# The last tile's order of embedding and gate groups, its sums of squares and stores, and a buffer for each carried state

**Profiler page.** The page is one execution under the profiler, slowest core; times in us unless marked ns, Lnnn a source line. Parts: engine busy times, 40 slices in busy tenths (PEclk is TensorE's granted clock), DMA queues, the critical chain, the costliest instruction groups (busy, mean ns, idle before and its releaser), DMA issues.

```text
span 756.8 us, 12655 instructions; the slowest of 8 cores (751.8 to 756.8 us)
## 1 busy us (share of the span) xinstructions
PE 727.7 (96%) x4022; PEld 400.4 (53%) x4022; DVE 502.1 (66%) x870; ACT 317.7 (42%) x536; POOL 222.5 (29%) x242
## 2 busy tenths in 40 slices
PE   4889999999899999999999999999999999999994
PEld 2345555555455555555555555555555555555552
DVE  3578677887465666566566576666766766677644
ACT  3446526443672112112212236734534634845364
POOL 3437342751020000000000020223823643361644
PEclk9999999999999999999999999999999999999998
DMA  9996000025429334443233333333574893387502
GB/s 168 212 182 220 22 1 2 1 38 98 93 36 165 72 56 70 79 76 58 56 56 58 56 60 73 72 77 56 136 134 77 139 215 63 56 171 154 147 1 91
DMA packets 13825, 68.04 MB, mean 90 GB/s; under 512 B 1728, under 2 KB 3904, under 8 KB 8512
## 3 DMA queue, kind: packets, MB, share of 16 engines
q0 software_dynamic: 8064, 49.96, 37.9%
q1 hardware_dynamic: 5696, 17.27, 6.6%
HBM read 108.59 MB, written 8.59 MB: 155 GB/s over the span
## 4 chain that ended last, share of the span: by engine, by line
PE 90%; DMA 6%; issue 1%; ACT 1%; DVE 1%; POOL 1%; POOLq 0%; SPq 0%; DVEq 0%; ACTq 0%
PE ps L811 29%; PE ps L799 29%; PE ps L686 13%; PE ps L773 7%; PE ps L828 7%; DMA arena<-xt 3%; PE ps L821 2%; PE ps L613 1%; DMA arena<-w_in 1%; DMA st_p<-arena 1%; PE ps L600 1%; PE ps L760 0%; ACT arena L514 0%; POOL arena L577 0%; POOL arena L644 0%
## 5 line engine op out<-in xcount | busy, mean ns | idle before, releaser
L767 DVE TENSOR_TENSOR arena<-arena,ps 128x416 f32<-128x416 f32 x360 | 210.0, 586 | 45.4 <-PE ps L773 11.2
L811 PE MATMUL ps<-arena 128*128 128x416 bf16 x1280 | 236.3, 339 | 0.0
L799 PE MATMUL ps<-arena 128*128 128x416 bf16 x1280 | 233.4, 341 | 2.0 <-DVE arena L802 2.0
L799 PEld LDWEIGHTS ps<-arena 128*128 128x128 bf16 x1280 | 125.6, 98 | 105.2 <-issue 7.7
L804 ACT ACTIVATE arena<-arena 128x416 bf16<-128x416 f32 x160 | 86.5, 547 | 223.4 <-DVE arena L802 223.0
L811 PEld LDWEIGHTS ps<-arena 128*128 128x128 bf16 x1280 | 125.2, 98 | 100.5 <-issue 1.2
L802 DVE SCALAR_TENSOR_TENSOR arena<-ps,arena 128x416 f32<-128x416 f32 x160 | 94.1, 590 | 104.8 <-PE ps L799 93.7
L686 PE MATMUL ps<-arena 128*128 128x416 bf16 (+1 forms) x640 | 125.4, 347 | 6.5 <-DMA arena<-w_in 3.8
L686 PEld LDWEIGHTS ps<-arena 128*128 128x128 bf16 x640 | 63.3, 99 | 62.0 <-issue 14.1
L561 POOL TENSOR_TENSOR arena<-arena 128x416 f32<-128x416 f32 (+1 forms) x47 | 67.0, 1434 | 92.4 <-DVE arena L561 58.9
L514 ACT ACTIVATE arena<-arena 128x416 bf16<-128x416 f32 (+1 forms) x120 | 71.1, 635 | 15.7 <-PE ps L811 5.7
(11 more groups left out here) (76 smaller groups left out, 445.4 us busy)
## 6 DMA issues: line engine op xcount, KB each, us to landing
arena<-w_up POOLq DMA_DIRECT2D x19, 1024.0 KB, 9.3
arena<-w_down POOLq DMA_DIRECT2D x19, 1024.0 KB, 8.9
yt<-arena SPq DMA_DIRECT2D x19, 416.0 KB, 5.8
arena<-xt SPq DMA_DIRECT2D x8, 832.0 KB, 8.3
arena<-w_in POOLq DMA_DIRECT2D x8, 512.0 KB, 19.8
arena<-w_out POOLq DMA_DIRECT2D x2, 1024.0 KB, 42.0
arena<-w_gate POOLq DMA_DIRECT2D x1, 2048.0 KB, 18.0
arena<-xt SPq DMA_DIRECT2D x4, 432.0 KB, 7.4
```

What stands on the lines that cost most here:

```text
L767: pg.op("dve", lambda e: e.tensor_tensor(out=xs(t, d), in0=xs(t, d), in1=PS[b][:, 0:TS[t]], op=ALU.add), c_dve(TS[t]), reads=[("ps", b), ( ...
L799: pg.op("pe", [lambda e, k=k: e.matmul(PS[b][:, 0:TS[t]], lhsT=UPB[j % 2][:, k, c * 128:(c + 1) * 128], rhs=hs(t, k), start=(k == 0), stop ...
L811: pg.op("pe", [lambda e, i=i, j=j, w=w, k=k: e.matmul(PS[b][:, 0:TS[t]], lhsT=DNB[j % 2][:, k, d * 128:(d + 1) * 128], rhs=FT[w % NFT][:, ...
```

**Starting point.**

| | before |
|---|---|
| time, median of 3 runs (lowest to highest) | 757.51 us (756.08 to 758.86) |
| the profiled execution: its time; span of its slowest core | 758.38 us; 756.8 us |
| busy: TensorE, VectorE, ScalarE, GpSimd | 727.7, 502.1, 317.7, 222.5 us |
| share of the span: the same | 96%, 66%, 42%, 29% |
| chain that ended last: TensorE; DMA | 90%; 6% |
| DMA store of the first state in that chain | 1.2% |

**Task.**

```python
def _layer(x, p, conv_hist, pool_hist, start, g_mix, w_in, w_conv, w_pool, pool_scale, w_out,
           g_mlp, w_up, w_down, g_ple, w_ple, w_ple_gate):
    h = _rms(x, g_mix)
    z = h @ w_in                            # columns [B | C | v | u]
    ...
    a, new_conv = _conv_mix(bg, cg, v, conv_hist, w_conv)              # new_conv: last 2 rows of C * v
    b, new_pool = _pool_mix(u, pool_hist, start, w_pool, pool_scale)   # new_pool: last 15 rows of u
    x = x + jnp.concatenate([a, b], axis=-1) @ w_out
    f = jax.nn.relu(_rms(x, g_mlp) @ w_up)
    x = x + (f * f) @ w_down
    x = x + (p @ w_ple) * jax.nn.sigmoid(_rms(x, g_ple) @ w_ple_gate)
    return x, new_conv, new_pool
# one layer (DEPTH = 1) for x_prompt (1, 16384, 1024) and for x_sample (8, 32, 1024), then _rms(x, g_final);
# _rms(x, g) = x * rsqrt(mean(x * x) + 1e-6) * g
```

**Patch.** Each carried state has a buffer of its own for its way out. On the last tile, embedding groups are recorded two chunks ahead of the evictions that use them, with their banks kept, and gate groups three to five chunks ahead are recorded between evictions. In the gate's norm VectorE alone adds the squares, of chunks 0 to 6 in place of 0 to 5, so two column sums (`onesum`) are left in place of three; in the final norm the column sums begin one chunk later. `finish` stores the output in eight stores of one chunk each, in the order 0, 2, 1, 4, 6, 3, 7, 5, in place of three of two chunks and two of one.

```diff
@@ -443,11 +443,12 @@
         c.hcv = piece("hcv", 4, n + 2)
         c.acc = piece("acc", 2, n)
         c.dT = piece("dT", 4, n, 2)
+        so_o = so_at[tag]
         c.so = vf32(so_o, 68).rearrange("p (c n) -> p c n", c=4); pg.place(("so", tag), so_o, 272)
         return c
 
     CP_o = r.p
-    so_o = ARENA_BYTES - 320
+    so_at = {"p": ARENA_BYTES - 320, "s": ARENA_BYTES - 640}
     CP = make_ctx("p", TM)
     CS = make_ctx("s", NSAMP)
 
@@ -574,8 +575,8 @@
             n = self.n
             self.square(k, ("act", "pool"))
             if 1 <= k <= top:
-                pg.op(("dve", "pool"), lambda e: e.tensor_tensor(out=self.at(0), in0=self.at(0), in1=self.at(k), op=ALU.add),
-                      (c_dves(n), c_pool(n)), reads=[("sqk", 0), ("sqk", k)], writes=[("sqk", 0)])
+                pg.op("dve", lambda e: e.tensor_tensor(out=self.at(0), in0=self.at(0), in1=self.at(k), op=ALU.add),
+                      c_dves(n), reads=[("sqk", 0), ("sqk", k)], writes=[("sqk", 0)])
 
         def known(self, b):
             ri = self.rk[1]
@@ -647,11 +648,10 @@
                     pg.op("dve", lambda e, k=k: e.scalar_tensor_tensor(out=xs(t, k), in0=xs(t, k), scalar=gcol[:, g, k:k + 1],
                                                                        in1=PS[b][:, 0:n], op0=ALU.mult, op1=ALU.mult),
                           c_dve(n), reads=[("x", t, k), ("ps", b), ("cst",)], writes=[("x", t, k)])
-            for ks in ((0, 1), (2, 3), (4, 5), (6,), (7,)):
-                lo, hi = ks[0], ks[-1] + 1
-                pg.dma("sp", lambda e, lo=lo, hi=hi: e.dma_start(
-                    out=yt[t][:, lo * n:hi * n].rearrange("p (k n) -> p k n", k=hi - lo), in_=X[t][:, lo:hi, :]), (hi - lo) * n / 2.0,
-                    reads=[("x", t, k) for k in ks], store=True)
+
+            for k in (0, 2, 1, 4, 6, 3, 7, 5):
+                pg.dma("sp", lambda e, k=k: e.dma_start(out=yt[t][:, k * n:(k + 1) * n], in_=X[t][:, k, :]), n / 2.0,
+                       reads=[("x", t, k)], store=True)
 
         def y(self, shared=()):
 
@@ -1094,37 +1094,49 @@
     for d in range(KD):
         dgroup([prev[0]], 4, d)
         N.xg((d,))
-        N.chunk(d, 5)
+        N.chunk(d, 6)
         if d >= 2:
             part(d - 2)
     sb = nextbank()
     kept.add(sb)
     part(6)
     N.onesum(sb, 0, True, False)
-    N.onesum(sb, 6, False, False)
+    N.onesum(sb, 7, False, True)
     part(7)
-    N.onesum(sb, 7, False, True)
     N.known(sb)
-    kept.discard(sb)
+
+    def embed(d):
+
+        b = cple(4, d)
+        kept.add(b)
+        pled.append(b)
+
     def hold4(d):
         b = nextbank()
         kept.add(b)
         held.append(cgate(4, d, range(KD), b))
-    for d in range(G, 6):
-        hold4(d)
+    pled = []
+    for d in range(2):
+        embed(d)
+        hold4(G + d)
+    kept.discard(sb)
     N, sb = NL[4], None
     for d in range(KD):
-        cev(4, d, (cple(4, d), held[d]), inps=d >= 6, load=N.load if d == 7 else None)
+        if d + 2 < KD and d != 5:
+            embed(d + 2)
+        cev(4, d, (pled[d], held[d]), inps=d >= 6, load=N.load if d == 7 else None)
         kept.discard(held[d])
-        if d < 2:
-            hold4(6 + d)
-        N.square(d, ("act", "pool") if d < 4 else ("act",) if d < 6 else ("pool",) if d == 6 else ("dve",))
-        if d == 4:
+        kept.discard(pled[d])
+        if d + 5 < KD:
+            hold4(d + 5)
+        if d == 5:
+            embed(7)
             sb = nextbank()
             kept.add(sb)
-        if d >= 4:
-            N.onesum(sb, d - 4, d == 4, False)
-    for k in range(4, KD):
+        N.square(d, ("act", "pool") if d < 5 else ("act",) if d < 6 else ("pool",) if d == 6 else ("dve",))
+        if d >= 5:
+            N.onesum(sb, d - 5, d == 5, False)
+    for k in range(3, KD):
         N.onesum(sb, k, False, k == 7)
     N.finish(sb, (1, 3, 5))
```

**Forecast.** TensorE was taken to end the waits on nearly the whole span; 3.7 us (stall) + 2.0 us (tail) + 0.7 us (stores) = 6.4 us, from 757.5 to 751.1 us, between 748.6 and 753.8.

**After the run.** The edit saved 0.51% of the run time.

The changed kernel took 753.70 us (median of 5 runs, 752.72 to 754.62), the kernel before 756.77 us beside it (median of 5, 756.08 to 758.86): ratio 0.9949 (95% interval 0.9932 to 0.9966), 3.9 us or 2.6 to 5.2 us less (the medians lie 3.1 us apart). Executions in which the cores of one die ran at a granted clock of 0.81 to 0.84 and took about 900 us are left out of all comparisons.

What follows compares the result with a forecast made beforehand.

Steps and rivals of the forecast that it cites:

- the stall: Ahead of the MLP: a buffer per state ends VectorE's 6.60 us wait; 2.05 + 1.7 = 3.7 us on core 1.
- the tail: Behind the last down-projection: one column sum less, earlier start, no TensorE idle time; together 2.2 us, counted as 2.0.
- the stores: Output stores at the end: one per chunk start about 1 us sooner, last issue is the last chunk's; 0.7 us, estimated.
- core 1 would still be the slowest: Without the stall: core 2, 5.0 us shorter, has less to win; core 1 stays slowest, so the full 3.7 us counts.
- one column sum less: Mean square of the gate's norm in the tail: two column sums instead of three, 0.70 us.
- an earlier start: Gate's norm in the tail: VectorE's adds may start the column sums 0.3 us sooner, by estimate.
- 1.2 us of idle TensorE: Tail's eight sums: the last gate value comes well before they are done, so TensorE loses its roughly 1.2 us idle time.
- The way to no gain that the prediction named: Reordered tail runs out of banks, loses 4 us; odd cores' stall returns as weight wait: about 757.5 us; within 0.3%, 0.05.

**Why the kernel became 3.9 us faster, and not 6.4.**

The larger cause of the measured gain, as far as it can be told, is the buffer for each state. Before, VectorE's copy of the second state waited for the store of the first to land, 4.8 to 6.6 us by core, and TensorE ran out of banks behind it. With the two buffers alone the kernel took 0.9962 of its time (0.9948 to 0.9976), 2.9 us less (1.8 to 3.9), and every core went from the first up-projection matmul to the first down-projection matmul in 23.9 to 24.0 us, where it had been 24.4 to 27.8 us. The second cause is the shorter tail behind the last down-projection, 1.4 us on every core. All of the change without these buffers gave 2.4 us (1.5 to 3.3); the two intervals overlap, so the order of the two causes is not shown.

The measured 753.70 us lies just inside the upper end, 753.8, of the range that was forecast around 751.1 us. That is the width of the range more than the sum of 6.4 us: each of its three terms, 3.7 us for the stall, 2.0 us for the tail and 0.7 us for the stores, came out too large.

**The stall: mechanism right, the slowest core's gain too large.** The prediction took the stall from core 1, 2.05 us of idle TensorE and 1.7 us because 16 matmuls behind it took 4.66 us in place of 2.97, and held that core 1 would still be the slowest without it. Core 1 did lose 3.9 us, but core 7 of the same execution, at 755.4 us in place of 756.8, lost only 1.5 us. Without the stall core 1 stands at 752.9 us and core 7 at 753.9 us: the slowest goes from 756.8 to 753.9 us, 2.9 us, which is what the buffers alone gave. The trace of the kernel before holds this, but the prediction set only core 2, 5.0 us shorter, against core 1: a stall has to be read on every core. Its length by core goes with a load: the state's store landed 0.15 to 0.18 us behind a 1 MB load of down-projection weights issued just ahead of it, that load took 8.2 to 10.0 us by core, and TensorE's idle time was the load's time less 8.0 us on each. The slow matmuls were also no fixed part of the stall. In the two profiled kernels that had it, TensorE idled 0.2 to 2.05 us on all 16 cores, and the rate fell on one of them.

**The tail: 2.0 us forecast, 1.4 us found.** The sum of terms was 0.70 us for one column sum less, 0.3 us for an earlier start and 1.2 us of idle TensorE. The first was right. The second had the wrong sign: with VectorE alone on the adds the sums started 0.26 us later behind the last down-projection's eviction (2.00 us in place of 1.74), because VectorE now adds one chunk more and runs its last two adds behind its last eviction, the second ending at 725.23 us with the first sum at 725.37. This is part of the price of the sum left out. The third was 0.94 us. 0.70 - 0.26 + 0.94 = 1.38 us, which all eight cores show. The parts don't add up singly: putting the old adds back into the changed kernel left 0.13 us of the 1.38 us, putting the old order back left 0.44 us. With the old order TensorE again stands for a square on ScalarE ahead of the last four sums; with the old adds it stands 0.38 us for a bank, and the logarithm starts 0.3 us later behind the last sum's record, for which the trace gives no cause. The way to no gain that the prediction named, a reordered tail that runs out of banks, did not come about: the profile of the changed kernel lists no wait of TensorE behind the tail's first sum.

**The stores: 0.7 us forecast, none found.** The step that failed is that the stores end the program. They do come through sooner behind the final logarithm, by 0.4 us on the mean of the cores, but the span ends with GpSimd's drain, the record that closes its queue: 752.8 us on core 7 against 751.8 us for the queue of stores, and in the kernel before, on core 1, already 756.6 against 756.1 us. From the final logarithm to the end it took 10.0 us before, after, and in the changed kernel with the five old stores. With GpSimd taken out of the final norm it took 9.3 to 9.7 us, although the last store was issued 0.8 us later. And on two cores of the kernel with the old order the stores came through 0.2 to 0.3 us after the drain, and the stretch took 10.2 to 10.3 us. The Trainium skill, "VectorE: DVE Perf Modes", section "The DRAIN you can't avoid", gives about 12 ns, constant on all five engines, for the drains of the runtime's own code at a program's start and end. The drains here stand on the line of the kernel's block; SPq's took 7 ns and GpSimd's 7.7 us, so that figure is no guide to them.

**Together.** 2.9 + 1.4 + 0 = 4.3 us, with the terms as they were found, against a measured 3.9 us (2.6 to 5.2). Left open: with everything but the state buffers the slowest core gained 2.4 us (1.5 to 3.3), where each core's trace shows 1.4 us. The mean over cores and executions fell by 1.8 us; the rest is a smaller gap from the mean to the slowest core, without a cause that the traces show.

**What to carry to other kernels.**

A store that sits between two uses of a small buffer puts its landing time into the engine that fills it next, and here that store landed only right behind a large load issued just ahead of it; a second buffer of 272 bytes a partition was worth 2.9 us here. Where the metric is the slowest core, work out a saving on every core and then take the largest span again, because the next slowest core may have less to save. Before sending stores off sooner, look at which queue's drain ends the program.

**What the hardware showed that was not expected.**

- GpSimd's drain at the end of the program ended 4.6 to 4.7 us after its last multiplication: before (core 1) 756.6 against 751.9 us, after (core 7) 752.8 against 748.2 us, and without GpSimd in the final norm (core 0) 745.1 against 740.4 us. In every trace with GpSimd in the final norm this drain ended 9.8 us behind the final logarithm, while the end of the stores moved between 8.5 and 10.05 us; so GpSimd's last work can hold the program's end even when the stores are through.
- A store of 34 KB took 7.5 to 9.3 us to land beside a 1 MB load of down-projection weights, 0.15 to 0.18 us behind the load's own landing, and 1.5 us once the load was through, in the kernel before. In the changed kernel the second store, issued 3.2 us after the first, landed 0.2 us behind it on seven of the eight cores and 0.5 us on the other. The Trainium skill, "DMA: Bandwidth & Descriptors", section "Queues, rings and completion order", says that each DMA engine takes turns between its queues packet by packet; the slow landing fits that, though no run here took the load away.
- After 2.05 us without matmuls core 1 of the kernel before ran at half rate for a while: 16 matmuls in 4.66 us where 2.97 us is the full rate, with a granted clock of 0.56 from 204.2 to 208.0 us (the lower level, 1.2 GHz, for most of that stretch, and 2.4 GHz for the rest of it). After 1.87 us on core 3 of the kernel with all but the state buffers, 16 matmuls took 2.97 us, with the clock at 1.00. With one such fall on 16 cores that had the stall, these runs show no limit for it.
